# Decay tables of a forgetting attention spread over the partitions by TensorE products instead of through device memory

**Trace summary.** One profiled execution on the slowest core, in us unless ns is written; L12 is line 12 of the kernel. 1 busy time (PEld: TensorE's weight loads), 2 busy tenths in 40 slices (PEclk: granted clock), 3 DMA queues, 4 the chain that ended last, 5 costly groups with the idle time before them and its releaser, 6 DMA issues.

```text
span 1708.2 us, 33949 instructions
## 1 busy us (share of the span) xinstructions
PE 1613.0 (94%) x14682; PEld 1331.4 (78%) x14682; DVE 891.5 (52%) x1587; ACT 700.6 (41%) x1266; POOL 117.5 (7%) x87
## 2 busy tenths in 40 slices
PE   7899999689999999998999999999998999999998
PEld 5788868569789797886878776778887788887886
DVE  3557354537384573732124788644244777777223
ACT  5442264463252533424123777632224433334122
POOL 0003000002223122321000000000000000000000
PEclk9999999899999999998899999999999999999999
DMA  6322203321020110205122000123343232233131
GB/s 205 99 74 75 99 25 111 128 75 51 9 75 10 50 34 17 61 10 132 26 74 75 26 2 2 38 74 99 99 148 93 92 98 83 91 99 99 62 123 62
DMA packets 110947, 124.18 MB, mean 73 GB/s; under 512 B 21544, under 2 KB 94632, under 8 KB 110416
## 3 DMA queue, kind: packets, MB, share of 16 engines
q1 hardware_dynamic: 103184, 105.83, 20.1%
q10 hardware_dynamic: 7616, 16.18, 2.8%
HBM read 117.79 MB, written 4.21 MB: 71 GB/s over the span
## 4 chain that ended last, share of the span: by engine, by line
PE 77%; DVE 12%; ACT 4%; issue 3%; DMA 2%; ACTq 1%; SPq 0%; DVEq 0%
PE bank L780 74%; PE bank L790 3%; ACT arena L1424 3%; DVE arena L2007 2%; DVE arena L2004 2%; DVE weights_lo L2004 2%; DVE ff_c L2007 1%; DVE act_lo L2004 1%; DVE ff_c L2004 1%; DMA weights<-in_w_in 1%; ACTq L643 1%; ACT weights_hi L1424 1%; DVE ff_c L2012 1%; DVE act_t L2004 1%; DMA arena<-in_x 1%
## 5 line engine op out<-in xcount | busy, mean ns | idle before, releaser
L1424 ACT ACTIVATE arena<-bank 128x512 f32<-128x512 f32 (+5 forms) x419 | 232.8, 575 | 591.2 <-PE bank L780 557.7
L780 PE MATMUL bank<-h_hi,weights_hi 128*128 128x512 f32 (+1 forms) x1008 | 406.0, 403 | 19.6 <-DVE weights_lo L2004 16.8
L2004 DVE TENSOR_TENSOR weights_lo<-weights,weights_hi 128x1024 fp32r<-128x1024 f32 (+1 forms) x190 | 240.4, 1266 | 314.7 <-ACT weights_hi L1424 305.5
L780 PE MATMUL bank<-arena 64*64 64x64 f32 (+6 forms) x7586 | 382.4, 252 | 23.2 <-issue 11.5
L780 PE MATMUL bank<-h_lo,weights_hi 128*128 128x512 f32 (+1 forms) x1008 | 397.4, 394 | 0.0
L780 PE MATMUL bank<-h_hi,weights_lo 128*128 128x512 f32 (+1 forms) x1008 | 397.3, 394 | 0.0
L780 PEld LDWEIGHTS bank<-arena 64*64 64x64 f32 (+3 forms) x7586 | 309.4, 142 | 73.6 <-issue 60.2
L1424 ACT ACTIVATE weights_hi<-weights 128x1024 fp32r<-128x1024 f32 (+1 forms) x190 | 200.0, 1053 | 189.5 <-PE bank L780 180.7
L780 PEld LDWEIGHTS bank<-h_hi,weights_hi 128*128 128x128 f32 (+1 forms) x1008 | 192.4, 191 | 71.1 <-DVE weights_lo L2004 22.2
L780 PEld LDWEIGHTS bank<-h_hi,weights_lo 128*128 128x128 f32 (+1 forms) x1008 | 192.0, 190 | 41.4
L780 PEld LDWEIGHTS bank<-h_lo,weights_hi 128*128 128x128 f32 (+1 forms) x1008 | 192.6, 191 | 38.1
(11 more groups left out here) (174 smaller groups left out, 1696.1 us busy)
## 6 DMA issues: line engine op xcount, KB each, us to landing
weights<-in_w_in SPq DMA_DIRECT2D x41, 1024.0 KB, 5.4
weights<-in_ffn_up SPq DMA_DIRECT2D x22, 1024.0 KB, 5.1
weights<-in_ffn_down SPq DMA_DIRECT2D x10, 1024.0 KB, 5.0
weights<-in_w_out SPq DMA_DIRECT2D x8, 1024.0 KB, 5.2
weights<-in_w_in SPq DMA_DIRECT2D x16, 256.0 KB, 4.5
weights<-in_w_branch_rwkv SPq DMA_DIRECT2D x4, 1024.0 KB, 5.0
weights<-in_w_branch_nsa SPq DMA_DIRECT2D x4, 1024.0 KB, 4.9
arena<-in_x SPq DMA_DIRECT2D x4, 512.0 KB, 6.6
```

The lines of the kernel that those rows point to most:

```text
L780: return pe.matmul(o, w, x, start=first, stop=last)
L1424: return act.activation(o, i, f, **kw)
L2004: return dve.tensor_tensor(o, a, b, op)
```

**Old kernel.**

- time, median of 3 (lowest to highest): 1709.09 us (1708.73 to 1710.37)
- the profiled execution: its time, its span: 1710.37 us, 1708.2 us
- mean granted TensorE clock in it: 0.979
- TensorE (PE) busy: 1613.0 us, 94%
- VectorE (DVE) busy: 891.5 us, 52%
- ScalarE (ACT) busy: 700.6 us, 41%
- TensorE's share of the chain that ended last: 77%
- load of a table of 4 heads (1024 KB), issue to landing: 4.4 us and 4.7 us

**Task.**

```python
def _forgetting_attention(q, k, v, log_f):      # log_f: (B, T, 8)
    c = jnp.cumsum(log_f, axis=1).transpose(0, 2, 1)
    scale = D ** -0.5
    for i in range(T // Q_BLOCK):               # Q_BLOCK = 128
        q0, q1 = i * Q_BLOCK, (i + 1) * Q_BLOCK
        s = jnp.einsum('bqhd,bkhd->bhqk', q[:, q0:q1], k[:, :q1]).astype(jnp.float32) * scale
        mask = (q0 + jnp.arange(Q_BLOCK))[:, None] >= jnp.arange(q1)[None, :]
        bias = jnp.where(mask, c[:, :, q0:q1, None] - c[:, :, None, :q1], 0.0)
        p = jax.nn.softmax(jnp.where(mask, s + bias, MASK_VALUE), axis=-1)
        outs.append(jnp.einsum('bhqk,bkhd->bqhd', p.astype(v.dtype), v[:, :q1]))
    return jnp.concatenate(outs, axis=1)
# first_block: h = rmsnorm(x); proj = h @ w_in; a gated linear recurrence (o_a), a windowed mean (o_b),
# this attention (o_c = _forgetting_attention(...) * silu(g_c)); x + rmsnorm(concat(o_a, o_b, o_c) @ w_out)
# second_block: a second layer (RWKV, sparse attention, feed-forward), which the change does not touch
```

**Change tried.** Before, SyncE stores the running sums to device memory, between two weight loads, and loads them back with the row of each head repeated on all 128 partitions, heads 0 to 3 ahead of the weights of `gc2`, heads 4 to 7 after the projection of `v`. After, TensorE multiplies the 8 rows with a constant selector for each head (8 x 128, ones in the row of the head), which gives the repeated row in a bank, and ScalarE copies it to `fc_tab`. Tables 0 to 3 stand ahead of quad 0, 4 and 5 ahead of quad 1, 6 and 7 ahead of quad 2. The copies of mask and identity in the form FP32R are gone, and the mask is added from the f32 originals. The selector is one more load at the start.

```diff
--- before.py
+++ after.py
@@ -97,7 +97,7 @@
 STATE_AFTER = {"gc3": 0, "u1": 1, "qc1": 2}
 
 
-def build_program(nc, d, x_saved, fc_saved, out):
+def build_program(nc, d, x_saved, out):
 
     with ExitStack() as ctx:
         sems = {}
@@ -203,8 +203,7 @@
         hg_masks = view(at + 5120, len(LEVELS), P)
         hg_reset = view(at + 6144, T)
         fc_abs, fc_ls = (view(at + 7168 + 512 * n, T) for n in range(2))
-        fc_sum = view(0, T, of=extra)
-        fc_first = view(512, 4, T, of=extra)
+        fc_sum, sel8 = view(0, T, of=extra), view(512, 8, P, of=extra)
         fc_e = fc_abs
         hg_f = f_a
         norm_1 = view(at, TT, D)
@@ -212,10 +211,8 @@
         fox_prob, fox_pt = view(at, 8, T), view(at + 4096, 8, T)
         fox_more = view(2048, 4, T)
         hg_stat = stat[:, 202:218]
-        fc_last = view(8192, 4, T)
+        fc_tab = view(8192, 8, T)
         at += 8192
-        mask_r, ident_r = named("mask_r", at, P), named("ident_r", at + P, P)
-        at += 2 * P
         assert at <= ARENA, at
 
         oa_t = named("oa_t", S0, KT, T, dtype=FP32)
@@ -339,6 +336,8 @@
                 total[0] += 1
 
             for s in range(quads + 3):
+                for h in table_heads(s) if tables else ():
+                    add(("B", h))
                 for b in range(2):
                     if s < quads:
                         for x in range(2):
@@ -375,6 +374,10 @@
         def turn_job(k, n):
 
             return n // (4, 2, 1, 1)[k % TT]
+
+        def table_heads(s):
+
+            return {0: (0, 1, 2, 3), 1: (4, 5), 2: (6, 7)}.get(s, ())
 
         jobs("n1", KT)
         for name in P1:
@@ -519,7 +522,6 @@
             return w.rearrange("(k p) c -> p k c", p=P)[:, :, a:b]
 
         uses = []
-        use_of = {}
         pieces = []
         released = []
         piece_of = {}
@@ -539,7 +541,6 @@
                 released.append((how, value))
                 if how == "job":
                     piece_of[value] = p
-                    use_of[value] = n
 
         def channels(job, *loads, apart=1):
 
@@ -652,9 +653,7 @@
 
         L_START = plan_loads("start", [(const[:, :], d["c_stay"]), (par[:, :], d["c_par"]),
                                        (pool_w, d["c_pool_w"]),
-                                       (inv_count, d["c_inv_count"])])
-        L_FIRST = plan_loads("fc_first", [(fc_first.rearrange("p h t -> p (h t)"), fc_saved[:, 0:4 * T].broadcast_to([P, 4 * T]))])
-        L_LAST = plan_loads("fc_last", [(fc_last.rearrange("p h t -> p (h t)"), fc_saved[:, 4 * T:8 * T].broadcast_to([P, 4 * T]))])
+                                       (inv_count, d["c_inv_count"]), (sel8[0:8], d["c_sel8"])])
         L_HG = plan_loads("hg", [(hg_masks, d["c_levels"]), (hg_reset, d["c_rwkv"][:, 1088:1600])])
         L_X1 = plan_loads("x1", [(x_tok, d["x"].rearrange("(i p) c -> p i c", p=P))])
         L_Y1 = plan_loads("y1", [(gain1, d["g_post"])])
@@ -741,23 +740,7 @@
         def _(sp):
             for i in range(TT):
                 sp.dma_start(x_tok[:, i, :], d["x"][i * P:(i + 1) * P, :]).then_inc(x_in[i], 16)
-            def load(name, pairs):
-                for dst, src in pairs:
-                    sp.dma_start(dst, src).then_inc(sem("loaded_" + name), 16)
-
             for n, loads in enumerate(uses):
-                if n == use_of[base["p1", "gc2"]]:
-
-                    sp.wait_ge(sem("fox_decay"), 1)
-                    sp.dma_start(fc_saved.rearrange("o (h t) -> (o h) t", h=FOX_HEADS), fc_sum[0:8, :]).then_inc(
-                        sem("fc_saved"), 16)
-                    sp.wait_ge(sem("fc_saved"), 16)
-                    load("fc_first", L_FIRST)
-                if n == use_of[base["y1"] + TT - 1] + 1:
-
-                    for i in range(TT):
-                        wait_full(sp, base["p1", "v"] + i)
-                    load("fc_last", L_LAST)
                 if n >= RAW_SLOTS:
 
                     wait_released(sp, [p for p in range(len(pieces)) if pieces[p][0] == n - RAW_SLOTS][-1])
@@ -878,7 +861,7 @@
                     if name == "fox":
                         for x in range(2):
                             j = order["S", s, 2 * b + x]
-                            ins = mm(ps(j)[:, at_ + w - P:at_ + w], ident_r, mask_r, False, True)
+                            ins = mm(ps(j)[:, at_ + w - P:at_ + w], ident, causal, False, True)
                             if last:
                                 fill(j, ins)
 
@@ -890,6 +873,9 @@
                                                   for m in units for x in range(k % TT + 1)])
 
                 for s in range(quads + 3):
+                    for h in table_heads(s) if name == "fox" else ():
+                        claim(pe, order["B", h])
+                        fill(order["B", h], mm(ps(order["B", h]), sel8[0:8, h, :], fc_sum[0:8, :]))
                     for b in range(2):
                         if s < quads:
                             scores(s, b)
@@ -1025,7 +1011,7 @@
                     wait_read(pe, base["p1", name])
             for i in range(TT):
                 wait_read(pe, base["p1", "v"] + i)
-            pe.wait_ge(sem("mask_ready"), 1)
+            pe.wait_ge(sem("fox_decay"), 1)
             attend("fox", (hg_squares, hg_spread))
             project_out("y1", (mix_hi, mix_lo), "mix_lo")
 
@@ -1488,6 +1474,8 @@
                     read(j, run(pt[:, first:first + m, 0:w], ps(j)[:, 0:m * w].rearrange("p (m w) -> p m w", m=m), ACT.Copy))
 
                 for s in range(quads + 2):
+                    for h in table_heads(s) if name == "fox" else ():
+                        copy_out(order["B", h], fc_tab[:, h, :])
                     if s >= 4:
                         wait_full(act, order["V", s - 4])
                     for b in range(2):
@@ -1510,9 +1498,6 @@
             stream_to(base["p1", "fc0"], 0)
             have(act, "start")
             norm_hi(0, "pre_norm")
-            have(act, "start")
-            run(mask_r, causal, ACT.Copy)
-            run(ident_r, ident, ACT.Copy).then_inc(sem("mask_ready"), 1)
 
             def level_exp(i):
 
@@ -2232,8 +2217,8 @@
 
             def fox_bias(u):
                 h = 4 * (u // (4 * TT)) + u % 4
-                have(dve, "fc_first" if h < 4 else "fc_last")
-                return (fc_first if h < 4 else fc_last)[:, h % 4, 0:(u // 4 % TT + 1) * P]
+                wait_read(dve, fox["B", h])
+                return fc_tab[:, h, 0:(u // 4 % TT + 1) * P]
 
             def fox_factor(k):
                 return dve.reciprocal(factors(k), sums(k))
@@ -2674,6 +2659,9 @@
     inv_count = np.zeros((P, 2, 512), f)
     for g, w in enumerate((2, 4, 8, 16)):
         inv_count[(g % 2) * DH:(g % 2) * DH + DH, g // 2] = 1.0 / np.minimum(t + 1.0, w)
+    sel8 = np.zeros((8, 8, P), f)
+    for h in range(8):
+        sel8[h, h] = 1
     rwkv = np.zeros((P, 1600), f)
     s, c = p % CHUNK, t[:, :CHUNK]
     by = lambda n: (s // n == c // n)
@@ -2693,7 +2681,7 @@
     order = [8 * (h // 8) + 4 * (h % 2) + h // 2 % 4 for h in range(16)]
     bias = np.where(seen[:, :, None, :], bias, BIG_NEG).astype(f)[:, :, order, :]
     v_mask = (p // 32 % 2 == np.arange(2)[None, :]).astype(f)
-    return {"c_stay": stay, "c_levels": levels, "c_inv_count": inv_count,
+    return {"c_stay": stay, "c_levels": levels, "c_inv_count": inv_count, "c_sel8": sel8,
             "c_rwkv": rwkv, "c_cmp_bias": bias.reshape(P, TT, 512), "c_cmp_01": seen.astype(f),
             "c_v_mask": v_mask}
 
@@ -2759,7 +2747,6 @@
         d[name] = d[name].broadcast_to([P, D])
     x_saved = nc.dram_tensor("x_saved", [T, D], FP32).ap()
     out = nc.dram_tensor("out_x", [T, D], FP32, kind="ExternalOutput").ap()
-    fc_saved = nc.dram_tensor("fc_saved", [1, FOX_HEADS * T], FP32).ap()
-    build_program(nc, d, x_saved, fc_saved, out)
+    build_program(nc, d, x_saved, out)
     r = run_bass_kernel_spmd(nc, [{f"in_{name}": v for name, v in arrays.items()}], core_ids=[0])
     return np.asarray(r.results[0]["out_x"]).reshape(1, T, D)
```

**Predicted.** TensorE was taken to bound the kernel where the change acts; products 6.8 us, masks 2.4 us and bank wait 0.7 us, less a few tenths of filled waits, gave +9.4 us: 1718.5 us, from 1714 to 1723 us.

**Outcome.** Slower: a run takes 1.2% more time than it did.

The changed kernel takes 1730.56 us as the median of 4 runs (1728.4 to 1734.35), against 1709.73 us of the kernel before in 4 runs (1708.73 to 1715.82): a ratio of 1.0116, 95% interval 1.0087 to 1.0147, or 20.8 us more. The execution in the profile took 1728.88 us, with a span of 1726.7 us and a mean granted clock of 0.971; before these were 1710.37 us, 1708.2 us and 0.979.

What follows compares the result with a forecast made beforehand.

Steps and rivals of the forecast that it cites:

- the other side: Attention, 218 to 228 us: tables keep TensorE busy, clock never falls to 0.50, returning some 3.5 us; same 9%, faster 5%.
- The tables' own price: Ahead of the attention scores on TensorE: eight 512-column f32 products at 0.85 us each, 6.8 us at full clock.
- The masks: Attention on TensorE: an f32 mask pair takes 0.48 us instead of about 0.33 us; sixteen pairs add 2.4 us.
- The order of the banks: Fourth quad's scores wait for the second spread product, not the first: about 0.7 us more than the 1.49 us wait.
- What was taken away: SyncE's store and two table loads lie off the path; ScalarE's mask and identity copies were also given nothing.

**Why the prediction had the direction right and the size wrong.**

The prediction was 1718.5 us, from 1714 to 1723 us, 9.4 us slower than before; measured were 1730.56 us, 20.8 us slower.

**The main cause of the outcome.** The change lengthens the first layer's attention, where TensorE bounds the kernel, by 19.06 us (58.30 to 77.36 us in the traces). By subtraction between traces, 7.83 us of that are the eight table products with the waits around them (66.31 us with 128-row tables and f32 masks, less 58.48 us with f32 masks alone, both without a low clock), 3.59 us are the masks in f32, and 7.64 us are clock: with the same products over 128 rows instead of 8 the attention was 11.05 us shorter, and 3.41 us of that the kernel before had lost to its own low clock already. In a second trace of the changed kernel the attention took 78.98 us, so there the clock's part is 9.3 us. The whole kernel with 128-row table products took 1720.07 us, about 10 us less than with 8 rows (1730.56 and 1729.8 us), and its granted clock was 0.978 to 0.982 in every run, against 0.969 to 0.975.

**The step that failed: the clock.** The prediction priced the new products at full clock and took the rest of the stretch as it was. It named a changed clock only for the other side: the tables would keep TensorE evenly busy and so hold the clock up, which would return 3.5 us. The busy time did rise, from 10.13 to 12.00 of the 12 us from 216 to 228 us, and the clock was at half for 27.3 us of the attention in place of 6.8 us. Of the 9.7 us by which the attention grew beyond the 9.4 us predicted, 7.6 us are this. A warning stood in the trace of the kernel before, where TensorE was busy for 5.85 of the 6 us from 216 to 222 us and was granted 0.72. The Trainium skill, "TensorE: Matmul & The Clock Gate", section "What's actually happening", says that the clock is set by how busy the engine has been recently. Read with the profile's busy time as the measure, that rule leads to the same mistake; the measurement decides, and here equal busy time with 8 and with 128 rows gave a granted clock of 0.50 and of 1.00 from 222 to 228 us.

**The tables' own price.** Predicted were 6.8 us for eight, 0.85 us each. Four of them took 3.63 us at full clock, 0.91 us each, so 7.3 us for eight, and 7.83 us with the waits (7.43 us by the kernels with FP32R masks, 65.73 less 58.30 us, both with 6.8 us at half clock). The price was 0.5 to 1 us small. It was read from 4.24 us that were taken to be at half clock throughout; the clock was 0.69 in their first microsecond and back at full before their end.

**The masks.** Predicted were 2.4 us from 0.33 to 0.48 us for a pair. At full clock a pair took 0.54 to 0.64 us to the next instruction, and the sixteen cost 3.59 us. The 0.12 us of an instruction in a long row of them did not hold for two products between others. With the masks alone in f32 the kernel took 1711.5 us, a ratio of 1.0012 (0.9993 to 1.003), which is between 1.2 us less and 5.1 us more than before and so leaves room for both 2.4 and 3.59 us. Its traced attention had none of the low clock of the kernel before, but the granted clocks of whole executions were the same (0.977 to 0.983 in 10 runs, 0.976 to 0.983 before), so no gain in clock by these masks is shown.

**The order of the banks.** A wait 0.7 us longer was expected where the scores of the fourth quad stand behind the spread products. The wait there was 1.49 us before, 1.63 us in the changed kernel and 1.84 us in the one with 128 rows: the right sign, 0.1 to 0.35 us. Its place was another: it now stands ahead of the transposes before these scores, and the scores follow without one.

**What was taken away, and the start.** The prediction had the store and the two table loads off the path. The traces fit that, with the attention beginning 0.84 us earlier in the changed kernel; no run takes them away alone. The prediction did not price the one load that was added: TensorE's first product waited for the selector and began at 12.05 us in place of 11.55 us. The gain came later, and by the clock: both kernels wait 3.24 us for weights at 55 us, and the first product behind it took 0.79 us before and 0.50 us after, a lower clock in the one execution. That is luck of the two executions, since in the second trace of the changed kernel the attention began at 210.38 us, later than before (209.21 us).

**What stays open.** The rows decide, by 8 against 128; how the clock goes between them is not settled, as 64 rows gave 1721.55 us with an interval that overlaps that of 128. Each kernel's time at half clock is from one trace (two of the changed kernel, 27.3 and 30.7 us). Whether f32 masks hold the clock up against FP32R ones stays open. With tables of 128 rows they had the higher clock (0.978 to 0.982 against 0.975 to 0.976). With the tables from memory the two forms do not differ (0.977 to 0.983 against 0.976 to 0.983), nor do they with tables of 8 rows (0.969 to 0.975 against 0.967 to 0.974), although the one traced execution with 8 rows and FP32R masks had 41.0 us at half, more than the 27.3 and 30.7 us with f32 masks. Why the rows matter to the clock is not shown; the runs show that they do.

**What to carry to other kernels.**

A product with few contraction rows took as long as one with all rows, and here it also brought the clock down for tens of microseconds around it. Where a small operand must be spread over the partitions in the middle of light work, keep it off TensorE if the load is hidden (this kernel was fastest so, at 1709.73 us), or widen the contraction with zeros (1720.07 us in place of 1730.56 us). When a change puts work on the bounding engine, price it twice, at the clock of the rows and with the stretch around it at half clock, and let the range hold both. And do not take the low clock of one trace for that of the kernel: set it beside the granted clock of every run.

**What the runs showed of the hardware.**

- Four f32 products of 512 columns took 3.63 us with 8 rows and 3.63 us with 128 rows at full clock. The Trainium skill, "TensorE: Matmul & The Clock Gate", section "Why this matters for your kernels", says the same of 32 rows against 128; the trace agrees, down to 8.
- The granted clock differed with the rows that the table products name, with TensorE equally busy (12.00 of 12 us from 216 to 228 us with 8 and with 128 rows). With 8-row tables 27.3, 30.7 and 41.0 us of the attention were at half (1.2 GHz), with 64 rows 3.4 us, with 128 rows 0 and 6.8 us, each from one trace. Over all runs the granted clock was 0.967 to 0.975 with 8 rows, 0.977 to 0.980 with 64 and 0.975 to 0.982 with 128. The added rows hold only zeros, so it was not useful work that held the clock.
- An idle stretch did not decide it alone: after the same wait of 3.24 us one execution ran at half clock for about 3 us and the other at full.
